# A hybrid decoder layer on eight cores: the SSD tile's epilogue moved into the next tile

## The chip, the cores and the metric

The kernel runs on all 8 cores of one Trainium2 chip. Each core runs the same program on its own share of the tokens, with no exchange between cores. The metric is the device time of one execution in microseconds (us), that of the slowest core. Five engines matter: TensorE (PE in the profile), VectorE (DVE), ScalarE (ACT), GpSimd (POOL) and SyncE (SP, which here only issues DMAs). Each works through its own instructions in order, and they meet at semaphores.

## What is computed

One layer of a decoder, on four prompts of 2048 tokens and on 128 short decode streams of 8 tokens. The part that the change touches is the SSD mixer (a chunked state-space scan), in chunks of 128 tokens:

```python
xdt = x * dt                                   # (tokens, 32 heads, 64)
da_cs = cumsum(dt * a)                         # inside the chunk
decay = exp(where(mask, da_cs[t] - da_cs[s], -inf))
y_diag = einsum(cb * decay, xdt)               # cb = C_t . B_s
y_off  = einsum(C, state_in) * exp(da_cs)
state  = state_in * exp(total) + einsum(B, xdt * exp(total - da_cs))
y = y_diag + y_off + d_skip * x
y = y * silu(z)
y = y * rsqrt(mean over each of 4 groups of 512 (y*y) + EPS) * norm_w
```

Its result is half of the input of the output projection `w_out`; a gated MLP gives the other half. After that come a norm, a residual, a convolutional FFN, and a norm and residual again.

## The kernel before

Each core goes through two *lite* groups (4 and 3 tiles of 128 tokens, in which only the SSD state is carried forward) and then three *full* groups: two of 4 prompt tiles, and one of one prompt tile and one sample tile (16 decode streams of 8 tokens). For a full group the phases follow one another, each closed by `S.barrier`: `phase0` (norm and transpose into `hT`), `gate_phase`, `ssd_phase`, `wout_phase`, `up_phase`, `down_phase`. A barrier makes every engine wait for the last instruction of every other and for the last DMA of every channel.

Inside `ssd_phase` the projection `ssd_inproj` comes first, then `ssd_scalars`, and then the loop over the tiles with `ssd_tile`. Nothing schedules the instructions: each engine's order is the order in which the Python code adds them, and a small tracker sets waits wherever two touch the same buffer (for PSUM, the same bank). `ssd_tile` for a full tile does this:

* On POOL `xdt` (x times dt) and `xdtd` (that times a decay), both 128 x 2048.
* On PE the product of B and C (`psum_f<-t_CT,t_BT`), copied to `cbT` by ACT, and four matmuls of the state copy `Sb` (`psum_f<-t_Sb,t_CT`), which DVE scales into the output buffer `ysb`.
* Eight head groups in a loop of three steps, staggered by hand. `stA(k)`: POOL makes a pair of operands `rhsUh`, `rhsUl` (two sets, by k modulo 2) and PE does three matmuls into PSUM bank 4 or 5. `stB(k)`: DVE adds into `Eh`, ACT takes the exponential into `E4` (shown as `t_E`). `stC(k)`: DVE multiplies by `cbT` into `Lh`, PE does four matmuls (`psum_f<-t_xdt,t_Lh`), and after each odd k DVE adds 512 columns to `ysb`.
* The state update: DVE scales `St`, PE does four matmuls `psum_f<-t_xdtd,t_Bt` in two banks, DVE adds each to `St`, ACT copies `St` to `Sb`.
* The epilogue: three operations of 128 x 2048 on POOL (`tmp` = D times x; `ysb` += `tmp`; `ysb` *= `sz`), four squares with sums on ACT, the reciprocal root, four scalings on ACT into `ynb` (which is the buffer `xdtd`), 16 transposes on PE, and 16 small operations on ACT that scale by the norm weight into `mixT`.

`ysb` and `tmp` exist once. After the tiles, `ws.end_phase` issues on POOL the first weight transfer of the next phase (`t_wslot<-w_out`), and the barrier follows.

The sample tile puts `sample_states` ahead of its head groups: 16 stream states of 1 MB are loaded into two buffers `sj` by SP, used and updated, and stored.

Of the kernel before, what the change touches and what calls it, by code (L numbers as in the profile page):

```python
# [324 lines left out]
def build(dbg_stop=10 ** 9):  # L325
# [41 lines left out]
    with contextlib.ExitStack() as es:  # L367
# [342 lines left out]
        def ssd_tile(i, t, full, L):  # L710
# [20 lines left out]
            ysb = L.get("ysb")  # L731
            if full:
# [48 lines left out]
                for k in range(10):  # L781
                    if k < 8:
                        stA(k)
                    if 0 <= k - 1 < 8:
                        stB(k - 1)
                    if 0 <= k - 2 < 8:
                        stC(k - 2)
            if True:
                if kind == "p":
                    K.tt(St[:, :].rearrange("p (h q) -> p h q", q=64), St[:, :].rearrange("p (h q) -> p h q", q=64),  # L790
                         b3(etot), ALU.mult)
                    for g in range(4):
                        bu = bank(g % 2)
                        K.mm(bu, L["Bt"][:, i, g * 128:(g + 1) * 128], xdtd[:, g * 512:(g + 1) * 512])
                        K.tt(St[:, g * 512:(g + 1) * 512], St[:, g * 512:(g + 1) * 512], bu, ALU.add)
                    K.cp(Sb[:, :], St[:, :], eng="act")

            if full:
                tmp = L["tmp"]
                K.tt(tmp[:, :].rearrange("p (h q) -> p h q", q=64), xs3, b3(dsk), ALU.mult, eng=PENG)  # L800
                K.tt(ysb[:, :], ysb[:, :], tmp[:, :], ALU.add, eng=PENG)
                K.tt(ysb[:, :], ysb[:, :], L["sz"][:, i, :], ALU.mult, eng=PENG)
                ssq4 = sm[:, 7, i, 0:4]
                for g in range(4):
                    K.act(tmp[:, g * 512:(g + 1) * 512], ysb[:, g * 512:(g + 1) * 512], AF.Square,
                          accum=ssq4[:, g:g + 1])
                r4 = sm[:, 7, i, 4:8]
                K.rsqrt(r4, ssq4, 1.0 / 512, EPS)
                ynb = L["ynb"]
                for g in range(4):  # L810
                    K.act(ynb[:, g * 512:(g + 1) * 512], ysb[:, g * 512:(g + 1) * 512], AF.Identity, scale=r4[:, g:g + 1])
                for half in range(2):
                    for c in range(8):
# [545 lines left out]
```

How the kernel before makes its waits and increments, by code:

```python
        def run(e, engobj):  # L193
            waited = {}
            for o in self.ops[e]:
                for d in o.deps.values():
                    if d.is_dma:
                        sem = sem_chan[d.chan]
                        val = d.sigval
                        if d.chan == "const":
                            val = 16 * self.chan_count["const"]
                        key = "c" + d.chan
                    else:
                        sem = sem_eng[d.eng]
                        val = d.sigval
                        key = "e" + d.eng
                    if val <= 0:
                        continue
                    if waited.get(key, 0) < val:
                        engobj.wait_ge(sem, val)
                        waited[key] = val
                if o.fn is None:
                    continue
                ins = o.fn(engobj)
                if o.is_dma:
                    ins.then_inc(sem_chan[o.chan], 16)
                elif o.signal:
                    ins.then_inc(sem_eng[e], 1)
```

## Time and profile before

| | us |
|---|---|
| median of 2 runs | 4123.96 (4122.61 to 4125.31) |
| the profiled execution, its own time | 4117.69 |
| its span on the slowest core (core 5) | 4116.1 |
| spans of the 8 cores | 4036.7 to 4116.1 |

The page of the profile gives the busy time of each engine over the span. The timeline lists an engine's instructions in order of time, with start, duration, and in square brackets the idle time ahead of it and what ended it. Three stretches hold the tiles of the full groups on core 5: about 691 to 872 us, 1970 to 2151 us and 3219 to 3456 us; all else is phases that the change does not touch.

### The profile page before, as it was taken

To read this page: it belongs to the slowest core of one execution; us is meant where nothing else is said; L and a number is where in the kernel's file an instruction comes from. 1 tells how busy PE (TensorE), PEld (TensorE's weight loads), DVE (VectorE), ACT (ScalarE), POOL (GpSimd) and SP (SyncE) were. 2 spreads that over 40 slices of the span, in tenths; PEclk is the share of its full clock that TensorE was granted. 3 is DMA by queue.
4 is the path that set the end of the run, shared out by engine and by line. 5 is a ranking of instruction groups with operands and counts; after the bars stand their busy time and mean duration, and the time that the engine had idled before them with its cause. 6 is when DMAs were issued, how large, how long until landed. Compare 5 with 4: busy or idle time off the path is not lost.

```text
span 4116.1 us, 49005 instructions; the slowest of 8 cores (4036.7 to 4116.1 us)
## 1 busy us (share of the span) xinstructions
PE 2723.9 (66%) x16714; PEld 1627.7 (40%) x16714; DVE 1634.4 (40%) x3681; ACT 903.5 (22%) x1883; POOL 774.5 (19%) x501
## 2 busy tenths in 40 slices
PE   4565787466599893789449399896466434456655
PEld 2242343146244572344118244385244102344444
DVE  3764227410576302126530377600224552066610
ACT  1223212320222102412330222201221222021100
POOL 0302003840111110000770111010000503011110
PEclk9786998568799996899559699998678556777778
DMA  7585876069799996958119699999879366999999
GB/s 126 69 135 106 118 104 84 1 79 136 130 144 144 136 145 174 143 82 125 21 21 123 143 142 144 143 140 145 186 132 143 74 239 110 162 138 143 143 145 162
DMA packets 666725, 512.30 MB, mean 124 GB/s; under 512 B 17136, under 2 KB 652272, under 8 KB 652656
## 3 DMA queue, kind: packets, MB, share of 16 engines
q0 software_dynamic: 649488, 392.84, 77.0%
q1 hardware_dynamic: 16992, 116.33, 7.9%
q8 instruction: 137, 2.24, 0.2%
q14 instruction: 108, 0.88, 0.1%
HBM read 858.92 MB, written 43.05 MB: 219 GB/s over the span
## 4 chain that ended last, share of the span: by engine, by line
PE 45%; DMA 24%; DVE 9%; issue 8%; ACT 6%; POOL 5%; another core or an unknown queue 2%; DVEq 0%; ACTq 0%; SPq 0%; POOLq 0%
PE psum_f L269 42%; DMA t_wx<-w_down 7%; DMA t_wslot<-w_in 5%; POOL t_ysb L292 2%; DMA t_wslot<-w_out 2%; PE psum_b L272 2%; DMA t_wslot<-w_down 2%; DVE t_acc L307 1%; DMA t_wx<-w_up 1%; DMA t_wslot<-w_up 1%; POOL t_rhsUl L292 1%; DMA o_sst_s<-t_sj 1%; DMA t_wx<-w_in 1%; DVE t_St L292 1%
## 5 line engine op out<-in xcount | busy, mean ns | idle before, releaser
L269 PE MATMUL psum_f<-t_hT,t_wx 128*128 128x512 bf16 (+2 forms) x3456 | 668.2, 356 | 94.0 <-DMA t_wx<-w_up 60.0
L269 PE MATMUL psum_f<-t_hT,t_wslot 128*128 128x512 bf16 (+2 forms) x3328 | 653.1, 359 | 92.2 <-DMA t_wslot<-w_in 34.4
L269 PEld LDWEIGHTS psum_f<-t_hT,t_wx 128*128 128x128 bf16 x3456 | 347.3, 102 | 402.3 <-issue 110.3
L269 PEld LDWEIGHTS psum_f<-t_hT,t_wslot 128*128 128x128 bf16 x3328 | 337.0, 103 | 387.9 <-issue 112.2
L307 DVE SCALAR_TENSOR_TENSOR t_fa<-t_fr,t_fcw,t_fa 128x512 f32<-128x512 f32 (+1 forms) x528 | 301.3, 612 | 0.0
L269 PE MATMUL psum_f<-t_wslot,t_hT 128*128 128x512 bf16 (+1 forms) x1120 | 234.0, 372 | 64.6 <-DMA t_wslot<-w_in 21.3
L307 DVE SCALAR_TENSOR_TENSOR t_p5y<-t_fo,t_small,t_nfo_sb 128x2048 f32<-128x2048 f32 x10 | 23.5, 2350 | 566.0 <-DMA t_nfo_sb<-nfo 557.8
L269 PE MATMUL psum_f<-t_wx,t_actT 128*128 128x256 bf16 x1672 | 203.7, 287 | 60.8 <-DMA t_wx<-w_down 60.6
L322 POOL DMA_DIRECT2D t_wslot<-w_in x49 | 56.1, 1145 | 955.8 <-PE psum_f L269 659.1
L307 DVE SCALAR_TENSOR_TENSOR t_p3m<-t_mo,t_small,t_nmo_sb 128x2048 f32<-128x2048 f32 x10 | 23.5, 2351 | 497.1 <-DMA t_nmo_sb<-nmo 488.9
L269 PEld LDWEIGHTS psum_f<-t_wx,t_actT 128*128 128x128 bf16 x1672 | 170.4, 103 | 93.3 <-issue 66.0
L322 POOL DMA_DIRECT2D t_wx<-w_up x84 | 96.3, 1153 | 587.6 <-issue 254.8
L307 DVE SCALAR_TENSOR_TENSOR t_acc<-t_raw,t_scw,t_acc 128x512 f32<-128x512 f32 (+2 forms) x336 | 195.3, 635 | 0.0
L272 PE MATMUL psum_b<-t_identb,t_p0xs 128*128 128x128 bf16 x272 | 31.7, 309 | 224.6 <-DVE t_p0xs L300 224.6
L269 PEld LDWEIGHTS psum_f<-t_wslot,t_hT 128*128 128x128 bf16 x1120 | 102.8, 103 | 195.1 <-issue 95.3
L269 PE MATMUL psum_f<-t_wx,t_mixT 128*128 128x256 bf16 x1280 | 151.4, 283 | 42.4 <-DMA t_wx<-w_out 42.3
L269 PE MATMUL psum_f<-t_wslot,t_mixT 128*128 128x256 bf16 x1280 | 149.6, 282 | 43.7 <-DMA t_wslot<-w_out 28.9
L315 ACT COPY t_fr<-psum_f 128x512 f32<-128x512 f32 (+1 forms) x264 | 124.5, 472 | 241.1 <-PE psum_f L269 241.1
L269 PE MATMUL psum_f<-t_wslot,t_actT 128*128 128x256 bf16 x1144 | 139.0, 286 | 45.5 <-DMA t_wslot<-w_down 38.9
L289 ACT ACTIVATE t_fgg<-t_fa 128x512 f32<-128x512 f32 (+1 forms) x132 | 73.8, 559 | 426.6 <-DVE t_fa L307 426.6
L269 PEld LDWEIGHTS psum_f<-t_wx,t_mixT 128*128 128x128 bf16 x1280 | 129.5, 102 | 64.0 <-issue 44.4
L269 PEld LDWEIGHTS psum_f<-t_wslot,t_mixT 128*128 128x128 bf16 x1280 | 129.1, 101 | 63.8 <-issue 44.9
(177 smaller groups left out, 3620.0 us busy)
## 6 DMA issues: line engine op xcount, KB each, us to landing
t_wslot<-w_in POOLq DMA_DIRECT2D x46, 2048.0 KB, 16.8
t_wx<-w_up POOLq DMA_DIRECT2D x84, 1024.0 KB, 51.2
t_wslot<-w_up POOLq DMA_DIRECT2D x48, 1024.0 KB, 51.5
t_wx<-w_down POOLq DMA_DIRECT2D x28, 1408.0 KB, 41.5
t_wx<-w_in POOLq DMA_DIRECT2D x18, 2048.0 KB, 43.5
t_wslot<-w_down POOLq DMA_DIRECT2D x20, 1408.0 KB, 43.2
t_wslot<-w_out POOLq DMA_DIRECT2D x12, 2048.0 KB, 28.4
t_wx<-w_out POOLq DMA_DIRECT2D x12, 2048.0 KB, 45.5
```

Of the source, the lines that this page charges most:

```text
L269: return self.S.add("pe", lambda e: e.matmul(out, lhsT, rhs, start=start, stop=stop), rd, [out])
L272: return self.S.add("pe", lambda e: e.transpose(out, in_, ident), [in_, ident], [out])
L289: return self.S.add("act", lambda e: e.activation(out, in_, func, **kw), rd, wr)
L292: return self.S.add(eng, lambda e: e.tensor_tensor(out, a, b, op), [a, b], [out])
L307: return self.S.add(eng, lambda e: e.scalar_tensor_tensor(out, a, s, b, op0, op1), rd, [out])
L315: return self.S.add("act", lambda e: e.copy(out, a), [a], [out])
L322: return self.S.add(eng, lambda e: e.dma_start(out=out, in_=in_), [in_], [out], chan=chan)
```

## The change

Four things are done. The state update becomes a function that in a full tile is called before the head groups and no longer after them. The epilogue becomes a closure that `ssd_tile` returns; the next tile calls it inside its head-group loop at k = 3, ahead of `stA(3)`, and the last tile's is called after the loop over tiles. For that the output buffer exists twice, the second one and `ynb` lying in `hT`, which is free by then. The 16 scalings on ACT after the transposes become two operations of 128 x 1024 on DVE. (Two DMA channels get other names and debugging code goes; neither moves an instruction.)

```diff
-        def ssd_tile(i, t, full, L):
+        def ssd_tile(i, t, full, L, pending=None):
...
-            ysb = L.get("ysb")
+            ysb = L["ysb2"][i % 2] if full else None
+            def state_update():
+                if kind == "p":
+                    K.tt(St[:, :].rearrange("p (h q) -> p h q", q=64), St[:, :].rearrange("p (h q) -> p h q", q=64),
+                         b3(etot), ALU.mult)
+                    for g in range(4):
+                        bu = bank(g % 2)
+                        K.mm(bu, L["Bt"][:, i, g * 128:(g + 1) * 128], xdtd[:, g * 512:(g + 1) * 512])
+                        K.tt(St[:, g * 512:(g + 1) * 512], St[:, g * 512:(g + 1) * 512], bu, ALU.add)
+                    K.cp(Sb[:, :], St[:, :], eng="act")
...
                     sample_states(i, t, L, da, ecs)
+                state_update()
...
                 for k in range(10):
+                    if k == 3 and pending is not None:
+                        pending()
                     if k < 8:
                         stA(k)
...
+            def epilogue():
...
+                    for half in range(2):
+                        for c in range(8):
+                            cc = half * 8 + c
+                            K.tr(psb[:, half, c * 128:(c + 1) * 128], ynb[:, cc * 128:(cc + 1) * 128], identb[:, :])
+                        K.tt(BIG["mixT"][:, 16 + half * 8:16 + half * 8 + 8, tc0:tc0 + 128],
+                             psb[:, half, :].rearrange("p (c t) -> p c t", t=128),
+                             mk(snw[:, half * 8:half * 8 + 8], [(1, 8), (0, 128)]), ALU.mult)
+            return epilogue
...
-                    L["ysb"] = pb("ysb", [128, 2048])
+                    L["ysb2"] = [pb("ysb", [128, 2048]),
+                                 hT[:, 0:8, :].rearrange("p a b -> p (a b)").bitcast(F32)]
                     L["tmp"] = pb("tmp", [128, 2048], F32 if has_s else BF16)
-                    L["ynb"] = L["xdtd"]
+                    L["ynb"] = hT[:, 8:12, :].rearrange("p a b -> p (a b)")
...
+                pend = None
                 for i, t in enumerate(tiles):
-                    ssd_tile(i, t, full, L)
+                    pend = ssd_tile(i, t, full, L, pend)
...
+                if pend is not None:
+                    pend()
```

POOL's order, in the kernel before, where the first full tile ends and the second begins:

```order
L292 TENSOR_TENSOR t_rhsUh<-t_Ubp,t_dah 128x512
L292 TENSOR_TENSOR t_rhsUl<-t_Ubp,t_dah 128x512
L292 TENSOR_TENSOR t_tmp<-t_xs,t_h 128x2048
L292 TENSOR_TENSOR t_ysb<-t_ysb,t_tmp 128x2048
L292 TENSOR_TENSOR t_ysb<-t_ysb,t_sz 128x2048
L292 TENSOR_TENSOR t_xdt<-t_xs,t_sm 128x2048
L292 TENSOR_TENSOR t_xdtd<-t_xdt,t_sm 128x2048
```

The same three epilogue operations in the changed kernel, where they stand in the middle of the second tile, between its third and its fourth pair of operands:

```order
L292 TENSOR_TENSOR t_rhsUl<-t_Ubp,t_dah 128x512
L292 TENSOR_TENSOR t_tmp<-t_xs,t_h 128x2048
L292 TENSOR_TENSOR t_ysb<-t_ysb,t_tmp 128x2048
L292 TENSOR_TENSOR t_ysb<-t_ysb,t_sz 128x2048
L292 TENSOR_TENSOR t_rhsUh<-t_Ubp,t_dah 128x512
```

They have gone past `xdt`, `xdtd` and three pairs of the next tile. On PE, the start of the second tile in the kernel before, with the state update's matmuls (`t_xdtd,t_Bt`) and the transposes (L272) of the tile ahead in front of it:

```order
L269 MATMUL psum_f<-t_xdt,t_Lh 128x64 x12
L269 MATMUL psum_f<-t_xdtd,t_Bt 128x512 x4
L272 MATMUL psum_b<-t_identb,t_xdtd 128x128 x16
L269 MATMUL psum_f<-t_CT,t_BT 128x128 x4
L269 MATMUL psum_f<-t_Sb,t_CT 128x512 x4
L269 MATMUL psum_f<-t_rhsUh,t_onesb 128x512
```

And in the changed kernel; each three rows that begin with `t_rhsUh` are one `stA`:

```order
L269 MATMUL psum_f<-t_Sb,t_CT 128x512 x4
L269 MATMUL psum_f<-t_xdtd,t_Bt 128x512 x4
L269 MATMUL psum_f<-t_rhsUh,t_onesb 128x512
L269 MATMUL psum_f<-t_rhsUl,t_onesb 128x512
L269 MATMUL psum_f<-t_Mnbp,t_identb 128x512
L269 MATMUL psum_f<-t_rhsUh,t_onesb 128x512
L269 MATMUL psum_f<-t_rhsUl,t_onesb 128x512
L269 MATMUL psum_f<-t_Mnbp,t_identb 128x512
L269 MATMUL psum_f<-t_rhsUh,t_onesb 128x512
L269 MATMUL psum_f<-t_rhsUl,t_onesb 128x512
L269 MATMUL psum_f<-t_Mnbp,t_identb 128x512
L269 MATMUL psum_f<-t_xdt,t_Lh 128x64 x4
L272 MATMUL psum_b<-t_identb,t_hT 128x128 x16
```

The tile's own state update now stands ahead of its first `stA`, and the 16 transposes of the tile before stand between `stC(0)` and `stA(3)`. On DVE the two new operations stand ahead of `stB(2)`, that is ahead of the third `Eh` (the difference, with what stands around it; the second tile's output buffer shows as `t_hT`):

```order
+L292 TENSOR_TENSOR t_Eh<-psum_f,t_sm 128x512 x2
+L292 TENSOR_TENSOR t_Lh<-t_E,t_cbT 128x512
+L292 TENSOR_TENSOR t_mixT<-psum_b,t_vec 128x8x128 x2
+L292 TENSOR_TENSOR t_Eh<-psum_f,t_sm 128x512
+L292 TENSOR_TENSOR t_Lh<-t_E,t_cbT 128x512
+L292 TENSOR_TENSOR t_hT<-t_hT,psum_f 128x512
```

So what waits for the third `Eh` now also waits for the transposes.

## Rows read from the trace of the kernel before

**Rows 1.** The page: the span, and busy time of each engine.

```profile
span 4116.1 us, 49005 instructions; the slowest of 8 cores (4036.7 to 4116.1 us)
...
PE 2723.9 (66%) x16714; PEld 1627.7 (40%) x16714; DVE 1634.4 (40%) x3681; ACT 903.5 (22%) x1883; POOL 774.5 (19%) x501
```

**Rows 2.** Busy time by stretch: the first full group's tiles (columns in the first line).

```profile
core 5: us, PE busy (x) PEld busy (x) DVE busy (x) ACT busy (x) POOL busy (x), PEclk, DMA share, GB/s
690.80:863.00 172.20, 80.61 (x324) 26.95 (x324) 87.17 (x121) 60.92 (x139) 152.83 (x85) 0.54 0.04 5
```

**Rows 3.** Timeline of POOL, first two full tiles, operand pairs left out (start, duration, engine).

```profile
695.21 3.62 POOL L292 TENSOR_TENSOR t_xdtd<-t_xdt,t_sm 128x2048 bf16<-128x2048 bf16 x1 [0.69 <-DVE t_sm L292]
...
715.66 3.80 POOL L292 TENSOR_TENSOR t_tmp<-t_xs,t_h 128x2048 bf16<-128x2048 bf16 x1
721.60 5.92 POOL L292 TENSOR_TENSOR t_ysb<-t_ysb,t_tmp 128x2048 f32<-128x2048 f32 x1 [2.14 <-DVE t_ysb L292]
727.66 4.05 POOL L292 TENSOR_TENSOR t_ysb<-t_ysb,t_sz 128x2048 f32<-128x2048 f32 x1
731.67 3.62 POOL L292 TENSOR_TENSOR t_xdt<-t_xs,t_sm 128x2048 bf16<-128x2048 bf16 x1
738.54 3.62 POOL L292 TENSOR_TENSOR t_xdtd<-t_xdt,t_sm 128x2048 bf16<-128x2048 bf16 x1 [3.25 <-ACT t_mixT L289]
...
759.00 3.80 POOL L292 TENSOR_TENSOR t_tmp<-t_xs,t_h 128x2048 bf16<-128x2048 bf16 x1
```

**Rows 4.** Timeline of POOL, the end of the first full group's tiles.

```profile
861.66 1.74 POOL L322 DMA_DIRECT2D t_wslot<-w_out  x1
880.70 5.03 POOL L322 DMA_DIRECT2D t_wx<-w_out  x3 [17.30 <-DMA t_wslot<-w_out]
```

**Rows 5.** Timeline of DVE and PE, last head groups and state update of the first full tile.

```profile
718.38 1.69 DVE L292 TENSOR_TENSOR t_Lh<-t_E,t_cbT 128x512 bf16<-128x512 bf16 x2
...
719.88 0.71 PE L269 MATMUL psum_f<-t_xdt,t_Lh 128*128 128x64 bf16 x8 [2.82 <-DVE t_Lh L292]
...
720.70 0.69 DVE L292 TENSOR_TENSOR t_ysb<-t_ysb,psum_f 128x512 f32<-128x512 f32 x1 [0.63 <-PE psum_f L269]
721.31 2.28 DVE L292 TENSOR_TENSOR t_St<-t_St,t_sm 128x2048 f32<-128x2048 f32 x1
...
724.60 1.18 PE L269 MATMUL psum_f<-t_xdtd,t_Bt 128*128 128x512 bf16 x2 [3.15 <-DVE t_St L292]
```

**Rows 6.** Timeline of PE and DVE, transposes and the start of the second tile.

```profile
735.97 2.42 PE L272 MATMUL psum_b<-t_identb,t_xdtd 128*128 128x128 bf16 x16 [10.19 <-ACT t_xdtd L289]
...
738.19 0.63 PE L269 MATMUL psum_f<-t_CT,t_BT 128*128 128x128 bf16 x4
...
741.09 1.29 DVE L292 TENSOR_TENSOR t_ysb<-psum_f,t_sm 128x512 f32<-128x512 f32 x2 [0.31 <-ACT t_mixT L289]
```

**Rows 7.** Timeline of PE, first and third matmul of the first tile's stA(0).

```profile
700.63 0.63 PE L269 MATMUL psum_f<-t_rhsUh,t_onesb 128*128 128x512 bf16 x1
...
701.49 0.63 PE L269 MATMUL psum_f<-t_Mnbp,t_identb 128*128 128x512 bf16 x1
```

**Rows 8.** Instructions on the tile hT (duration ns min/median/max, first and last start).

```profile
L292 DVE TENSOR_TENSOR t_hT<-psum_b,t_vec x54: 1211/1220/1225, 27.4 to 3619.6; 128x1024 bf16<-128x1024 bf16 x54
```

**Rows 9.** Timeline of DVE in a lite group, a state scaling beside POOL's xdtd.

```profile
176.26 4.37 DVE L292 TENSOR_TENSOR t_St<-t_St,t_sm 128x2048 f32<-128x2048 f32 x1 [2.09 <-ACT t_Sb L315]
```

**Rows 10.** Timeline of POOL and DVE, third full group (prompt tile, then sample tile).

```profile
3243.82 3.79 POOL L292 TENSOR_TENSOR t_tmp<-t_xs,t_h 128x2048 f32<-128x2048 bf16 x1
...
3267.41 3.62 POOL L292 TENSOR_TENSOR t_xdtd<-t_xdt,t_sm 128x2048 bf16<-128x2048 bf16 x1 [3.20 <-ACT t_mixT L289]
...
3275.90 2.29 DVE L292 TENSOR_TENSOR t_sj<-t_sj,t_Ej 128x2048 f32<-128x2048 f32 x1 [15.17 <-ACT t_sjb L315]
...
3417.80 1.04 POOL L292 TENSOR_TENSOR t_rhsUh<-t_Ubs,t_dah 128x512 bf16<-128x512 bf16 x1 [142.80 <-PE psum_f L269]
...
3431.13 3.80 POOL L292 TENSOR_TENSOR t_tmp<-t_xs,t_h 128x2048 f32<-128x2048 bf16 x1
...
3437.00 4.49 POOL L292 TENSOR_TENSOR t_ysb<-t_ysb,t_tmp 128x2048 f32<-128x2048 f32 x1 [2.07 <-DVE t_ysb L292]
```

More of the change, by code:

```diff
@@ L787, in ssd_tile @@
                         stC(k - 2)
[L788 to L791, printed above, removed]
-                    for g in range(4):
[L793 to L813, printed above, removed]
-                        cc = half * 8 + c
-                        K.tr(psb[:, half, c * 128:(c + 1) * 128], ynb[:, cc * 128:(cc + 1) * 128], identb[:, :])
-                    for c in range(8):
-                        cc = half * 8 + c
-                        K.act(BIG["mixT"][:, 16 + cc, tc0:tc0 + 128], psb[:, half, c * 128:(c + 1) * 128], AF.Identity,
-                              scale=snw[:, cc:cc + 1])
@@ new lines, in ssd_tile @@
+            if not full:
+                state_update()
+                return None
+            def epilogue():
+                    tmp = L["tmp"]
+                    K.tt(tmp[:, :].rearrange("p (h q) -> p h q", q=64), xs3, b3(dsk), ALU.mult, eng=PENG)
+                    K.tt(ysb[:, :], ysb[:, :], tmp[:, :], ALU.add, eng=PENG)
+                    K.tt(ysb[:, :], ysb[:, :], L["sz"][:, i, :], ALU.mult, eng=PENG)
+                    ssq4 = sm[:, 7, i, 0:4]
+                    for g in range(4):
+                        K.act(tmp[:, g * 512:(g + 1) * 512], ysb[:, g * 512:(g + 1) * 512], AF.Square,
+                              accum=ssq4[:, g:g + 1])
+                    r4 = sm[:, 7, i, 4:8]
+                    K.rsqrt(r4, ssq4, 1.0 / 512, EPS)
+                    ynb = L["ynb"]
+                    for g in range(4):
+                        K.act(ynb[:, g * 512:(g + 1) * 512], ysb[:, g * 512:(g + 1) * 512], AF.Identity, scale=r4[:, g:g + 1])
+                    for half in range(2):
[5 more added lines that the diff above has]
+                             mk(snw[:, half * 8:half * 8 + 8], [(1, 8), (0, 128)]), ALU.mult)
@@ L822, in sample_states @@
             sm = L["sm"]
-            ysb = L.get("ysb")
+            ysb = L["ysb2"][i % 2]
             xdtd = L["xdtd"]
```

6 lines of the change are left out of this document (2 added, 4 removed).

## The prediction

> **What bounds the kernel now.** I read the page first. Over the whole span PE is the busiest engine and POOL works 19% of it [rows 1], so nothing that shortens POOL's work seems worth much. The average hides the stages. The busy time by stretch shows the tiles of the first full group, 172.2 us, with POOL busy for 152.8 of it (89%), DVE for half and PE for 47% at a granted clock of 0.54 [rows 2]: there POOL sets the pace. Its timeline shows how. From the end of the eighth operand pair of one tile (the start of `tmp`, 715.66) to that of the next (759.00) is 43.34 us [rows 3]; I call this the period, and the point itself Z, and give times as Z+. In it POOL works for about 38 us and waits twice: 2.14 us ahead of the addition to `ysb`, for DVE's last head group, and 3.25 us ahead of `xdtd`, whose buffer the epilogue holds until PE has transposed it. The addition takes 5.92 us; the same one in the sample tile takes 4.49 [rows 3, 10]. The full groups have 4, 4 and 2 tiles, so 7 tiles have a predecessor: 6 prompt tiles and the sample tile.
>
> The end of a group matters too. The last multiplication of the epilogue ends where the weight transfer is issued, 861.66, and the next phase begins with its landing: POOL's next issue, 880.70, had waited 17.30 us for it [rows 4]. So what follows the multiplication on ACT and PE is covered there, and a group ends with POOL.
>
> **What the change takes off POOL.** The 3.25 us go, since `ynb` leaves `xdtd`. The 2.14 us go in the tiles with a successor, since the epilogue comes a third of a tile later; the group's last tile keeps them. The addition falls to 4.5 us everywhere, because the state scaling (2.28 us on DVE, begun at 721.31, just ahead of POOL's addition at 721.60) no longer lies beside it [rows 5]. Together 6.8 us for each period and 1.5 for each group's end.
>
> The row for this shows who pays: `Lh` on DVE began at 718.38 during `tmp`, took 1.69 us for two, and the first can only have ended after `tmp` did (719.46); a state scaling begun beside `xdtd` took 4.37 us in place of 2.28 [rows 3, 5, 9]. One engine waits for the other's whole instruction. The Trainium skill (SBUF — State Buffer, Who interferes with whom) says the same: a DVE operation with two SBUF inputs and a GpSimd one that reads SBUF exclude each other for the whole instruction, and the earlier one wins. By that rule a scaling moved beside the operand pairs delays POOL once by its own length, where POOL, as shown below, would wait anyway; if instead the slowdown went wherever the scaling goes and stayed on the path, the 1.5 us of all 10 tiles would be no gain and the sum would be 15 us higher.
>
> **What it adds: the start of a tile.** PE now has the four state matmuls ahead of `stA(0)`, and they need DVE's scaling and its additions. In the row order: PE ends the old tile's last head group at 719.88 + 0.71 = Z+4.9; from the start of `t_CT,t_BT` to the end of the four scalings into `ysb` it takes 742.38 - 738.19 = 4.2 us, so Z+9.1 [rows 5, 6]. The state scaling and its matmuls take from 721.31 to 725.78, 4.5 us [rows 5], so PE is free at Z+13.7. The first matmul of `stA(0)` takes 0.6 us [rows 7] and frees the operand of the third pair at Z+14.3. POOL has meanwhile done `xdt` and `xdtd` (Z+7.3) and two pairs. A pair costs (759.00 - 742.16)/8 = 2.1 us [rows 3], so Z+11.5, or Z+13.6 with the scaling's lock of 2.1 us. It starts the third pair at 14.3 where it could have at 11.5: 2.8 us lost. In a group's first tile `xdtd` ends at 698.83 and the pairs before ran without a gap, the third from about 703.0. Now DVE's scalings into `ysb` end at 701.6 (2.8 us after `xdtd`, from the same kind of instruction), the state matmuls 4.5 us later, and the pair starts at 706.9: 4.0 us lost. Between nothing (were PE waiting for something else) and the 4.5 us of the whole update, I take 2.8 and 4.0.
>
> **What it adds: the middle of a tile.** The third pair ends at Z+16.4. POOL then does `tmp` (3.8), gives way to one `Lh` (0.4), and does the addition (4.5) and the multiplication (4.05): T = Z+29.1. Nothing else of the tile runs beside it, for PE's next instructions are the transposes, and DVE's next are the two operations on them. From the end of the multiplication (731.71) to that of the transposes it takes 738.39 - 731.71 = 6.7 us [rows 3, 6]. Only then does PE do `stA(3)`, whose first matmul frees the buffer for POOL's sixth pair at T+7.3. POOL had done the fourth and fifth at T+4.1 (two sets of buffers): 3.2 us lost. DVE's two operations into `mixT` are new; the nearest row is the same form into `hT`, 1.22 us each [rows 8], so the second ends at T+8.0. Then `Eh` (0.6 us to the next), `Lh`, which waits for POOL's operation in progress (T+9.8), four matmuls (0.4 to 0.5), the addition to `ysb` (0.69 [rows 5]) and beside it `stA(4)`, whose first matmul ends at T+10.9. The seventh pair waits for that (1.5 us lost) and runs to T+13.0; in the same manner `stA(5)` gives the last pair at T+13.4 (0.4 lost), and it ends at T+15.5. That is the next Z: a period of 29.1 + 15.5 = 44.6 us, 1.3 more than now. The 16 operations that leave ACT were covered, since a group's end is POOL's and inside a group PE was through before them; I cost them at nothing, and were they on the path they would bring back about 3 us for each group.
>
> **The third group.** Before, the sample tile's first state scaling started at 3275.90, 32.1 us after Z (3243.82) and 8.5 us after `xdtd` began. Now `xdtd` begins at Z+3.6, and with 0.5 us for the new order the scaling comes at Z+12.6, 19.5 us sooner, while Z is 4.0 us later [rows 10]. The 16 states run as they do, by their transfers. POOL's third pair comes at 3417.8 - 19.5 + 4.0 = 3402.3; then come 2.4 us for the pair, 12.4 for the epilogue that was left over, and 15.5: Z = 3432.6 where it was 3431.1, 1.5 us more, and its own end is unchanged.
>
> **The sum.** Two groups of 4.0 + 3 x 1.3 - 1.5 = 6.4 us, and 1.5: 14.3 us more. The profiled execution took 4117.7, which gives 4132.0. The median of the runs shown is 6.3 us above that execution; for half of it I say **4135 us**.
>
> **Rivals.**
> *A, POOL no longer waits* (7%). The pipeline does what its form suggests: the period is POOL's work alone, 7.3 + 16.8 + 3.8 + 0.4 + 4.5 + 4.05 = 36.9 us, 6.4 less than now, six times; two ends give 3.0, and the third group 7.5 (no 4.0 and no 5.0 of stalls). That is 49 less: 4069 us. For it speaks that POOL is busy 89% of the stretch [rows 2]; against it that PE takes its instructions in order and the transposes need the whole epilogue first.
> *B, the refill stays slow* (15%). After the transposes the pairs come at the round of PE, DVE and ACT (matmuls 0.4, addition 0.7, `Eh` 0.7, `Lh` up to 1.3 with the wait for POOL) of about 3.3 us, not at 2.1, to the end of the tile. From T+7.3 that costs 5 us in each of the 7 tiles: 35 more, 4167 us. It decides where Z minus T passes 18 us. Against it: DVE has only some 2 us of work for each pair, and in the rows before the loop kept POOL's pace.
> *C, the state update costs nothing* (15%). PE gets its matmuls done while POOL makes the first pairs. Then 3 x 4.0 and 6 x 2.8 go, 29 us: 4103 us. For it: PE is half idle; against it: DVE cannot start the scaling before Z+9.1.
>
> My forecast has 60%; 3% is left for something else, such as a change in the weight transfers of other phases. A measurement of this kernel can tell about 2% from no change, here 82 us. For slower by that each of the 7 tiles would have to lose 12 us, which no row bears, and even A stays under it for faster. So faster 2%, within 2% 95%, slower 3%. The range goes from below C to just short of B, 4095 to 4162 us.
>
> **What would show it.** On POOL: no wait ahead of `xdtd`; one of about 1 to 3 us ahead of the third pair in each full tile; one of about 3 ahead of the sixth and a smaller one ahead of the seventh; the addition at 4.5 us; a period of 44 to 45 us. On PE: a wait of some 12 us ahead of the transposes, where it is 10.19 now [rows 6]. In the third group: the first state scaling 15 us earlier, the group's last transfer no earlier. The forecast is wrong if the third pair starts without a wait, if the period is under 42 or over 47 us, or if the phases outside the tiles differ by more than a few us.

## The result

The changed kernel is slower, by a little: the ratio of its time to that of the kernel before, taken on the same chip, is **1.0122 [1.0093, 1.0152]**. On the 4120.9 us that the kernel before took there that is about 50 us more (38 to 63), so about 4171 us; the forecast was 14 us more, 4135, and a range up to 4162. It is inside the 2% that were called "within", and outside the range. (The medians of all runs, 4182.9 and 4120.9 us, include disturbed ones; the ratio does not.)

| | before | after |
|---|---|---|
| profiled execution, its own time | 4117.7 us | 4144.9 us |
| spans of the 8 cores, mean | 4075.5 us | 4115.5 us |
| first group's tiles, mean of the 8 cores | 170.8 us | 190.4 us |
| second group's tiles | 170.8 us | 190.8 us |
| third group's tiles | 224.6 us | 231.5 us |
| sum of the three | 566.2 us | 612.7 us |

A group's tiles are measured on POOL, from the start of its first `xdt` to the issue of `t_wslot<-w_out`. The three stretches grow by 46.5 us. The cores' spans grow by 40.0 us in the mean of one execution each (all that lies outside the tiles is 6.5 us shorter), and the timed ratio says 50, from 38 to 63. So the loss lies in the tiles, and what is left over is within the scatter of single executions.

The page of the kernel after, span and busy times:

```profile
span 4143.3 us, 48641 instructions; the slowest of 8 cores (4084.1 to 4143.3 us)
...
PE 2697.7 (65%) x16565; PEld 1630.3 (39%) x16714; DVE 1682.4 (41%) x3701; ACT 861.4 (21%) x1723; POOL 772.8 (19%) x501
```

Nothing in it tells where 40 us went: POOL's busy time is even 2 us shorter than in [rows 1]. The busy time by stretch of the kernel after, for the first group's tiles on core 5 (the core that [rows 2] show; from here on all rows are of core 5):

```profile
core 5: us, PE busy (x) PEld busy (x) DVE busy (x) ACT busy (x) POOL busy (x), PEclk, DMA share, GB/s
678.59:868.85 190.26, 73.26 (x324) 27.23 (x324) 102.92 (x127) 47.28 (x87) 149.48 (x84) 0.59 0.01 2
```

POOL does 149.5 us of work, 3 less than in [rows 2], but in 190.3 us: it is busy for 79% where it was for 89%. The whole loss is waiting on POOL. Its timeline in the kernel after shows where it waits (the second and third pair of the first tile, then the first period, from 707.43 to 754.69, and the start of the next):

```profile
689.57 3.09 POOL L292 TENSOR_TENSOR t_rhsUl<-t_Ubp,t_dah 128x512 bf16<-128x512 bf16 x1
...
694.52 1.04 POOL L292 TENSOR_TENSOR t_rhsUh<-t_Ubp,t_dah 128x512 bf16<-128x512 bf16 x1 [1.86 <-PE psum_f L269]
...
712.24 3.62 POOL L292 TENSOR_TENSOR t_xdt<-t_xs,t_sm 128x2048 bf16<-128x2048 bf16 x1 [4.81 <-PE psum_f L269]
716.01 5.61 POOL L292 TENSOR_TENSOR t_xdtd<-t_xdt,t_sm 128x2048 bf16<-128x2048 bf16 x1
...
727.57 3.61 POOL L292 TENSOR_TENSOR t_tmp<-t_xs,t_h 128x2048 bf16<-128x2048 bf16 x1
731.32 4.05 POOL L292 TENSOR_TENSOR t_ysb<-t_ysb,t_tmp 128x2048 f32<-128x2048 f32 x1
735.52 4.05 POOL L292 TENSOR_TENSOR t_ysb<-t_ysb,t_sz 128x2048 f32<-128x2048 f32 x1
...
746.77 1.04 POOL L292 TENSOR_TENSOR t_rhsUh<-t_Ubp,t_dah 128x512 bf16<-128x512 bf16 x1 [3.21 <-PE psum_f L269]
...
750.18 1.04 POOL L292 TENSOR_TENSOR t_rhsUh<-t_Ubp,t_dah 128x512 bf16<-128x512 bf16 x1 [1.37 <-PE psum_f L269]
...
752.66 1.04 POOL L292 TENSOR_TENSOR t_rhsUh<-t_Ubp,t_dah 128x512 bf16<-128x512 bf16 x1 [0.26 <-PE psum_f L269]
...
760.20 3.62 POOL L292 TENSOR_TENSOR t_xdt<-t_xs,t_sm 128x2048 bf16<-128x2048 bf16 x1 [5.51 <-PE psum_f L269]
```

The waits of 3.21, 1.37 and 0.26 us are those that the prediction named. The 4.81 and 5.51 us ahead of `xdt`, and an `xdtd` of 5.61 us where [rows 3] have 3.62, are new. The DVE and PE rows beside them, from the timeline of the kernel after:

```profile
711.72 0.37 PE L269 MATMUL psum_f<-t_xdt,t_Lh 128*128 128x64 bf16 x4 [0.67 <-DVE t_Lh L292]
...
715.87 2.28 DVE L292 TENSOR_TENSOR t_St<-t_St,t_sm 128x2048 f32<-128x2048 f32 x1
...
727.95 3.52 DVE L292 TENSOR_TENSOR t_Lh<-t_E,t_cbT 128x512 bf16<-128x512 bf16 x1
...
743.78 2.42 PE L272 MATMUL psum_b<-t_identb,t_hT 128*128 128x128 bf16 x16 [11.80 <-ACT t_hT L289]
745.08 2.45 DVE L292 TENSOR_TENSOR t_mixT<-psum_b,t_vec 128x1024 bf16<-128x1024 bf16 x2 [13.62 <-PE psum_b L272]
...
758.08 0.41 DVE L292 TENSOR_TENSOR t_Lh<-t_E,t_cbT 128x512 bf16<-128x512 bf16 x1
```

The old tile's last four matmuls on `xdt` end at 712.09, and POOL's next `xdt` begins at 712.24. The buffer `xdt` exists once; POOL may not write the next tile's values before PE has read the old ones for the last time. The state scaling begins at 715.87, 0.14 us ahead of `xdtd`, and `xdtd` takes 2.0 us longer.

The end of the first group (POOL and DVE, kernel after):

```profile
850.52 3.62 POOL L292 TENSOR_TENSOR t_tmp<-t_xs,t_h 128x2048 bf16<-128x2048 bf16 x1
850.76 3.66 DVE L292 TENSOR_TENSOR t_Lh<-t_E,t_cbT 128x512 bf16<-128x512 bf16 x1
...
859.83 0.69 DVE L292 TENSOR_TENSOR t_hT<-t_hT,psum_f 128x512 f32<-128x512 f32 x1 [0.63 <-PE psum_f L269]
860.66 4.05 POOL L292 TENSOR_TENSOR t_hT<-t_hT,t_tmp 128x2048 f32<-128x2048 f32 x1 [6.52 <-DVE t_hT L292]
864.86 4.05 POOL L292 TENSOR_TENSOR t_hT<-t_hT,t_sz 128x2048 f32<-128x2048 f32 x1
868.85 1.74 POOL L322 DMA_DIRECT2D t_wslot<-w_out  x1
```

The addition waits 6.52 us for DVE, where it waited 2.14 in [rows 3]. An `Lh` of an earlier head group began just after `tmp` and took 3.66 us, instead of the 0.41 that one takes with POOL idle (758.08, above). The three head groups behind it were late by that. From `tmp` to the issue it takes 18.33 us, where it took 16.00.

The third group (timeline of the kernel after, DVE's first state scaling of the sample tile, then POOL):

```profile
3244.78 2.79 DVE L292 TENSOR_TENSOR t_sj<-t_sj,t_Ej 128x2048 f32<-128x2048 f32 x1 [1.26 <-ACT t_sjb L315]
...
3383.10 1.04 POOL L292 TENSOR_TENSOR t_rhsUh<-t_Ubs,t_dah 128x512 bf16<-128x512 bf16 x1 [133.64 <-PE psum_f L269]
...
3423.14 4.49 POOL L292 TENSOR_TENSOR t_hT<-t_hT,t_tmp 128x2048 f32<-128x2048 f32 x1 [6.51 <-DVE t_hT L292]
...
3431.77 1.74 POOL L322 DMA_DIRECT2D t_wslot<-w_out  x1
```

The third pair comes 180.8 us after the group's first `xdt` (3202.26), where it came after 198.7 (3417.80 - 3219.14, the start of that `xdt`): 17.8 sooner, since the states start sooner (their first scaling, counted from the same point, 14.2 us sooner). Then the epilogue that is left over and the pairs take 16.6 of it back, and the end waits 6.51 us where it waited 2.07 [rows 10].

### The profile page after: what moved, and what is told of

The parts are those of the page before. It is cut to its first block, busy times and chain, and to the rows that moved or that the text cites. A ratio compares the mean times of both kernels' runs of the same rounds, so it can differ in the third digit from the quotient of the medians.

```text
span 4143.3 us, 48641 instructions; the slowest of 8 cores (4084.1 to 4143.3 us)
## 1 busy us (share of the span) xinstructions
PE 2697.7 (65%) x16565; PEld 1630.3 (39%) x16714; DVE 1682.4 (41%) x3701; ACT 861.4 (21%) x1723; POOL 772.8 (19%) x501
## 4 chain that ended last, share of the span: by engine, by line
PE 45%; DMA 22%; DVE 11%; issue 9%; ACT 6%; POOL 5%; another core or an unknown queue 2%; DVEq 0%; ACTq 0%; SPq 0%; POOLq 0%
PE psum_f L269 42%; DMA t_wx<-w_down 5%; DMA t_wslot<-w_in 4%; DMA t_wslot<-w_up 4%; DMA t_wslot<-w_out 2%; DMA t_wslot<-w_down 2%; PE psum_b L272 2%; DVE t_St L292 1%; DVE t_acc L307 1%; DMA t_wx<-w_in 1%; POOL t_ysb L292 1%; POOL t_hT L292 1%; PE psum_b L269 1%; DVE t_sj L292 1%
## 5 line engine op out<-in xcount | busy, mean ns | idle before, releaser
L269 PE MATMUL psum_f<-t_hT,t_wx 128*128 128x512 bf16 (+2 forms) x3407 | 666.7, 357 | 88.1 <-DMA t_wx<-w_up 50.4
L272 PE MATMUL psum_b<-t_identb,t_p0xs 128*128 128x128 bf16 x272 | 31.7, 311 | 225.5 <-DVE t_p0xs L300 225.5
L269 PE MATMUL psum_f<-t_wslot,t_mixT 128*128 128x256 bf16 x1280 | 149.4, 282 | 44.1 <-DMA t_wslot<-w_out 30.0
## 6 DMA issues: line engine op xcount, KB each, us to landing
t_wslot<-w_up POOLq DMA_DIRECT2D x48, 1024.0 KB, 50.4
t_wx<-w_in POOLq DMA_DIRECT2D x18, 2048.0 KB, 42.6
```

Source lines behind the costliest of these rows:

```text
L269: return self.S.add("pe", lambda e: e.matmul(out, lhsT, rhs, start=start, stop=stop), rd, [out])
L272: return self.S.add("pe", lambda e: e.transpose(out, in_, ident), [in_, ident], [out])
```

## The experiments

The first theory drawn from these rows (S in the texts on record) was that the missing copy of `xdt` makes the loss. Its rival R puts the loss on the state update, which now stands at the start of a tile. Later texts have L, that DVE and POOL shut each other out of instructions with operands in SBUF, and that this decides what a removed wait is worth, against S2, that buffers and the order of instructions explain everything without it. All results in one table; lengths are means of the 8 cores, in us, and "sum" is the change of the three groups together against before. Period is Z to Z, the shortest and the longest of the three in the first group on core 5.

| kernel | groups of 4 tiles | third | period | sum | ratio to before |
|---|---|---|---|---|---|
| before | 170.8, 170.8 | 224.6 | 43.3 | | |
| after | 190.4, 190.8 | 231.5 | 47.3 to 48.0 | +46.5 | 1.0122 [1.0093, 1.0152] |
| e1_xdt2 | 192.1, 192.3 | 232.1 | 46.3 to 49.5 | +50.3 | 1.0101 [1.0080, 1.0122] |
| e2_state_late | 195.8, 196.6 | 233.9 | 49.7 to 50.5 | +60.1 | 1.0155 [1.0097, 1.0214] |
| e3_before_state_early | 173.8, 173.4 | 225.6 | 43.4 to 43.5 | +6.6 | 0.9998 [0.9972, 1.0025] |
| e4_before_ynb | 161.7, 162.0 | 225.1 | 40.3 | -17.4 | 0.9986 [0.9947, 1.0025] |
| e6_xdt2_quarters | 179.2, 179.5 | 227.6 | 43.4 to 45.9 | +20.1 | 1.0069 [1.0039, 1.0098] |
| e5_split | 157.0, 156.9 | 217.5 | 38.2 to 38.4 | -34.8 | 0.9924 [0.9901, 0.9947] |
| e7_split_quarters | 164.7, 164.7 | 206.0 | 41.1 to 41.3 | -30.8 | 0.9932 [0.9911, 0.9953] |
| e8_before_quarters | 167.3, 167.1 | 221.7 | 41.8 to 42.1 | -10.1 | 0.9971 [0.9930, 1.0012] |
| e9_state_k2 | 190.3, 189.6 | 230.4 | 48.0 to 48.3 | +44.1 | one execution |
| e10_block | 173.0, 172.5 | 225.5 | 42.3 to 42.6 | +4.8 | one execution |
| e11_mix_act | 188.2, 188.4 | 228.4 | 46.8 to 47.9 | +38.8 | one execution |

For the nine kernels with an interval, the sum over the tiles lies in it or at its edge (1% is 41 us). The tiles explain the whole times, and a group's length, which scatters by about 1 us, tells more than the whole time does: the intervals of e1, e2 and e6 overlap that of the kernel after, so those three are told from it by their tiles alone. The last three are judged by the tiles too.

### e1_xdt2: a second xdt in the changed kernel

```diff
-            xdt, xdtd = L["xdt"], L["xdtd"]
+            xdt, xdtd = (L["xdt2"][i % 2] if full else L["xdt"]), L["xdtd"]
...
+                    L["xdt2"] = [L["xdt"], hT[:, 12:16, :].rearrange("p a b -> p (a b)")]
```

> The changed kernel with one more thing: xdt exists twice (the second in a free part of hT), so POOL need not wait for PE's last head-group matmul before it writes the next tile's xdt. Theory S (the single xdt buffer): the wait of 4.8 to 5.5 us ahead of xdt goes, the one ahead of the third operand pair (about 3 us) that was forecast comes back, and the period falls from 47.9 to about 44.6 us; a group of four tiles, from the first xdt to the w_out transfer, falls from 190.3 to about 181 us, and the kernel is about 24 us faster than the changed one, 0.6% over the kernel before. Rival R (the state update placed early is the cost): xdt's wait only moves; the period stays at 47 us or more and the time within 5 us of the changed kernel's.

The wait ahead of `xdt` is gone, and the groups of four are not shorter but 1.7 and 1.5 us longer. The timeline of this kernel (the second tile's `xdt` shows as `t_hT`; the last row is the third pair of the third tile):

```profile
718.11 3.79 POOL L292 TENSOR_TENSOR t_hT<-t_xs,t_sm 128x2048 bf16<-128x2048 bf16 x1
...
720.31 5.63 DVE L292 TENSOR_TENSOR t_Lh<-t_E,t_cbT 128x512 bf16<-128x512 bf16 x2
...
722.04 3.62 POOL L292 TENSOR_TENSOR t_xdtd<-t_hT,t_sm 128x2048 bf16<-128x2048 bf16 x1
...
726.08 0.37 PE L269 MATMUL psum_f<-t_xdt,t_Lh 128*128 128x64 bf16 x4 [3.39 <-DVE t_Lh L292]
...
735.27 1.04 POOL L292 TENSOR_TENSOR t_rhsUh<-t_Ubp,t_dah 128x512 bf16<-128x512 bf16 x1 [5.44 <-PE psum_f L269]
...
784.78 1.04 POOL L292 TENSOR_TENSOR t_rhsUh<-t_Ubp,t_dah 128x512 bf16<-128x512 bf16 x1 [8.44 <-PE psum_f L269]
```

POOL now begins `xdt` at Z, while DVE still has two `Lh` of the old tile to do. They take 5.63 us in place of 0.8: the first ends with POOL's `xdt`, the second with `xdtd`. The old tile's last matmuls begin at Z+8.0 (718.11 to 726.08), where in the kernel after they begin at Z+4.3 (707.43 to 711.72). All that PE and DVE do at the start of the new tile is late by 3.7 us, and POOL stands before its third pair for 5.44 us, where in the kernel after it did not stand there at all. In this first period that still costs less than what was saved: 46.3 us against 47.3. The loss comes in the two later ones. There four `Lh` are open at Z and not two, the wait ahead of the third pair is 8.44 us (784.78), and the period is 49.4 and 49.5 us against 47.9 and 48.0. So S named a real wait and had its worth wrong: without the wait POOL runs into DVE's work and holds up what it will wait for. R's numbers for this run did come out, a period of 47 us or more and a time like that of the kernel after; whether its cause did is for e2 and e3 to tell. The Trainium skill (SBUF — State Buffer, Who interferes with whom) puts it so: "A DVE instruction with two SBUF inputs contends with a GpSimd instruction that reads SBUF", and "Issue order, not op shape, decides who blocks". By that rule the 5.63 us are two waits for whole POOL operations, and the trace agrees, for the second `Lh` ends at 725.94, 0.28 us after `xdtd`.

### e2_state_late and e3_before_state_early: the state update alone

e2 puts the state update of the changed kernel back to the tile's end; e3 moves it to the tile's start in the kernel before. The edit of e2:

```diff
                     sample_states(i, t, L, da, ecs)
-                state_update()
...
+            state_update()
             if not full:
-                state_update()
                 return None
```

> The changed kernel with the state update back behind the head groups; the pending epilogue, the second output buffer and the two DVE operations stay. Theory S: xdt still waits 5.5 us for PE, and now xdtd waits for the state matmuls too (they read xdtd), so the period rises from 47.9 to about 50.6 us and a group of four to about 195 us; the time is 5 to 10 us over the changed kernel's. Rival R: with the state update out of the start of the tile the period falls to 43 to 45 us, a group to about 175 to 180, and the time is 20 us or more under the changed kernel's.

> The kernel before with the state update alone placed ahead of the head groups. Theory S: it costs 4.0 us in a group's first tile, about 1.4 us ahead of the third pair in the others, and gives back 1.4 us in each addition to ysb, which no longer meets the state scaling; a group of four goes from 170.9 to about 173 us, the time stays within 0.2% of before. Rival R: it alone costs most of the 19.5 us, a group of 185 us or more, the time 0.8% over before.

e2 has the longest tiles of all: 5 to 6 us for a group of four more than after. POOL waits twice at the start of a tile (timeline of e2):

```profile
716.09 3.62 POOL L292 TENSOR_TENSOR t_xdt<-t_xs,t_sm 128x2048 bf16<-128x2048 bf16 x1 [4.80 <-PE psum_f L269]
724.19 3.62 POOL L292 TENSOR_TENSOR t_xdtd<-t_xdt,t_sm 128x2048 bf16<-128x2048 bf16 x1 [4.48 <-PE psum_f L269]
```

With the state update behind the head groups, PE reads the old `xdtd` last of all, and POOL waits for that too. In its place the lock on `xdtd` goes, 5.61 to 3.62 us: 4.48 - 1.99 = 2.5 us for a period, and 50.4 - 47.9 = 2.5 us is what the second period grew (the three grew by 2.4 to 2.6). e3 makes a group of four 2.8 us longer than before: 4.0 in the first tile (28.8 against 24.86 us to Z), and next to nothing in the others (43.5 against 43.3), because the addition goes from 5.92 to 4.05 us as the state scaling leaves it, and the scaling holds one operation of a pair for 3.09 us instead. At the group's end, where no pair follows, 1.8 us are won. R falls twice over: the early state update costs about 3 us for a group in the kernel before, and saves 5 in the changed one.

### e4_before_ynb: the buffer alone

```diff
-                    L["ynb"] = L["xdtd"]
+                    L["ynb"] = hT[:, 8:12, :].rearrange("p a b -> p (a b)")
```

> The kernel before with ynb alone moved out of xdtd into hT. Both theories: the 3.25 us wait ahead of xdtd goes and nothing takes its place, since the wait for PE's last reader of xdt and xdtd is covered by the epilogue on POOL; the period falls from 43.34 to 40.1 us, a group of four from 170.9 to about 161.1, the time by about 22 us (ratio 0.9945). Against that: the third operand pair waits for PE, which has the transposes and the state product ahead of stA(0); then the period stays above 41.5 us.

The wait of 3.25 us ahead of `xdtd` [rows 3] goes and nothing takes its place; the period falls from 43.3 to 40.3 and the group by 9 us. S and R both forecast this, so it does not part them. For the whole kernel the 17 us cannot be told from none.

### e6_xdt2_quarters: what the lock costs

To see whether the length of POOL's operations is what hurts DVE in e1, `xdt` and `xdtd` are made in four operations of 512 columns each, all else as in e1.

```diff
+            for g in range(4):
+                K.tt(q3(xdt, g), q3(xs_i, g), b3q(dt, g), ALU.mult, eng=PENG)
+            for g in range(4):
+                K.tt(q3(xdtd, g), q3(xdt, g), b3q(dte, g), ALU.mult, eng=PENG)
```

> The changed kernel with the second xdt buffer of e1, and xdt and xdtd each made by four POOL operations of 512 columns in place of one of 2048. Theory L (the lock): in e1 the wait ahead of xdt went, but the last two Lh operations of a tile then met xdt and xdtd back to back on POOL and each waited for a whole one (5.63 us for the two), so the next tile started as late as before. With pieces of about 1 us each Lh waits under 1 us: the last head-group matmul comes at about Z+5 and not Z+8.3, the wait ahead of the third pair falls from 5.4 to about 3 us, the period from 49.4 to about 45 us, a group of four from 192 to about 180 (the end of the group, where tmp is still one operation, stays at 18 us after Z). Rival S2 (the buffers and the in-order queues alone, POOL and DVE do not hold each other up): a period of 49 us and a group of 192 us, whatever the size of the pieces.

The timeline of e6, the same place as in e1:

```profile
706.61 4.40 POOL L292 TENSOR_TENSOR t_hT<-t_xs,t_sm 128x512 bf16<-128x512 bf16 x4
...
708.82 2.48 DVE L292 TENSOR_TENSOR t_Lh<-t_E,t_cbT 128x512 bf16<-128x512 bf16 x2
...
711.44 0.37 PE L269 MATMUL psum_f<-t_xdt,t_Lh 128*128 128x64 bf16 x4 [0.81 <-DVE t_Lh L292]
```

The same two `Lh` now wait for a quarter each: 2.48 us. The last matmuls begin at Z+4.8 (706.61 to 711.44) and not at Z+8.0, and the group is 13 us shorter than e1's, although POOL's own work grew (4.40 and 4.22 us in place of 3.79 and 3.62). 1.7 of the 13 us are in the first tile, the rest in the periods. Work, buffers and order are those of e1; what changed is the length of POOL's operations. Quarters also let other engines wait for a part of `xdt` or `xdtd` only, but `Lh` reads neither of them, so that cannot be what shortens it. That shows L.

### e9_state_k2: the lock on xdtd alone

In the changed kernel the state update moves from ahead of `stA(0)` to ahead of `stA(2)`, away from `xdtd`.

```diff
                     sample_states(i, t, L, da, ecs)
-                state_update()
...
                 for k in range(10):
+                    if k == 2:
+                        state_update()
```

> The changed kernel with one thing moved: the state update stands after the first two stA, at k = 2, and not ahead of stA(0), so PE's order no longer holds the third pair. Theory L: the wait of 1.9 us ahead of the third pair in a group's first tile goes, but the state scaling meets one of POOL's operations wherever it is, and the wait for xdt (5.5 us) stays; first tile from 28.8 to about 27 us, period 47 to 48 us, a group of four about 188. Rival R: the update ahead of stA(0) is the main cost; the period falls under 45 us, a group to 178.

The timeline of e9:

```profile
716.80 3.62 POOL L292 TENSOR_TENSOR t_xdt<-t_xs,t_sm 128x2048 bf16<-128x2048 bf16 x1 [5.54 <-PE psum_f L269]
720.56 3.62 POOL L292 TENSOR_TENSOR t_xdtd<-t_xdt,t_sm 128x2048 bf16<-128x2048 bf16 x1
...
728.12 3.10 POOL L292 TENSOR_TENSOR t_rhsUh<-t_Ubp,t_dah 128x512 bf16<-128x512 bf16 x1
```

`xdtd` is back at 3.62 us, but the scaling now meets a pair, which takes 3.10 in place of 1.03: the lock's 2 us moved and were not saved. Period and group stay as in the kernel after. The first tile did gain 1.6 us, and the periods gave 1.2 of it back on core 5.

### e11_mix_act: the two new operations on DVE

Sixteen operations on ACT, as in the kernel before, in place of the two on DVE.

```diff
-                        K.tt(BIG["mixT"][:, 16 + half * 8:16 + half * 8 + 8, tc0:tc0 + 128],
-                             psb[:, half, :].rearrange("p (c t) -> p c t", t=128),
-                             mk(snw[:, half * 8:half * 8 + 8], [(1, 8), (0, 128)]), ALU.mult)
+                        for c in range(8):
+                            cc = half * 8 + c
+                            K.act(BIG["mixT"][:, 16 + cc, tc0:tc0 + 128], psb[:, half, c * 128:(c + 1) * 128], AF.Identity,
+                                  scale=snw[:, cc:cc + 1])
```

> The changed kernel with its 2 DVE operations into mixT undone to the 16 on ACT. DVE has 2.4 us less in front of the third Eh, ACT 4.2 us more in front of its exponential. The forecast had put no price on this part: period 47 to 48 us, a group of four within 2 us of 190.4. If the two DVE operations are part of the loss, the period falls by their 2.4 us to 45.5.

2.3 us shorter for a group, just outside the 2 us that were expected, and the periods fall by 0.1 to 0.5 us and not by 2.4: this part of the change is not where the loss is, and if anything costs a little.

### e5_split and e10_block: a pipeline that pays

e5 keeps the idea and mends what the rows showed: two `xdt`; `tmp` at the end of its own tile; the state update at k = 2, and behind it the old tile's addition and multiplication (in the sample tile these stand ahead of `sample_states`); and the part on ACT and PE (squares, root, scaling, transposes, the scalings into `mixT` by ACT) in six pieces, one after each step from k = 4 on.

```diff
+                    if k == 2:
+                        state_update()
+                        if kind == "p" and pending is not None:
+                            pending[0]()
...
+                    if pending is not None and k >= 4:
+                        pending[1](k - 4)
```

In e10 the last part is one block, at k = 4:

```diff
-                    if pending is not None and k >= 4:
-                        pending[1](k - 4)
+                    if pending is not None and k == 4:
+                        for n in range(6):
+                            pending[1](n)
```

> A version of the changed kernel in which no engine is to stand still for the epilogue: with the second xdt buffer; tmp at its own tile's end; the state update after the first two stA; the addition and multiplication of the tile before on POOL ahead of the third pair; the squares, scalings, transposes and 16 ACT operations in six pieces, one after each of the steps k = 4 to 9. If the stalls of the changed kernel come from the transposes and ACT work standing as one block in front of stA(3), the period falls to about 38.5 us (POOL's work of some 36 and 2 for the state scaling), a group of four to about 155 us, the third group's end comes 5 us sooner than before's, and the time is about 35 us under the kernel before (0.99). Theory L adds: the last Lh operations still meet tmp and xdt back to back, and the state scaling may meet the addition, so the period can stay at 40 to 41 us, a group at 162.

> The version e5_split with one thing undone: what the epilogue does on ACT and PE stands as one block after the step k = 4, not in six pieces. If the block is what costs (the exponentials and the operand matmuls queue behind some 10 us of it, with two buffers of slack), POOL waits ahead of a pair again, 5 to 8 us in all, the period goes from 38.3 to about 44 us and a group of four from 157 to about 175. If not, the period stays under 40 us and what e5_split gained over the changed kernel came from POOL's order alone.

The busy time by stretch of e5, its first group, and the timeline of POOL over its first period (pairs left out):

```profile
689.39:846.41 157.02, 76.98 (x324) 28.11 (x324) 103.17 (x121) 58.59 (x135) 151.87 (x85) 0.55 0.04 5
```

```profile
716.69 3.62 POOL L292 TENSOR_TENSOR t_tmp<-t_xs,t_h 128x2048 bf16<-128x2048 bf16 x1
720.26 3.80 POOL L292 TENSOR_TENSOR t_hT<-t_xs,t_sm 128x2048 bf16<-128x2048 bf16 x1
724.21 3.62 POOL L292 TENSOR_TENSOR t_xdtd<-t_hT,t_sm 128x2048 bf16<-128x2048 bf16 x1
...
732.14 4.06 POOL L292 TENSOR_TENSOR t_ysb<-t_ysb,t_tmp 128x2048 f32<-128x2048 f32 x1
736.34 5.93 POOL L292 TENSOR_TENSOR t_ysb<-t_ysb,t_sz 128x2048 f32<-128x2048 f32 x1
...
755.13 3.79 POOL L292 TENSOR_TENSOR t_tmp<-t_xs,t_h 128x2048 bf16<-128x2048 bf16 x1
```

POOL is busy for 151.87 of 157.02 us, 97%; there is no wait in the period, only locks (5.93 for 4.05). 14 us for a group less than before, and in the whole 31 us less: **0.9924 [0.9901, 0.9947], which beats both kernels**. e10 has the same work in the same buffers and is 16 us longer for a group. In a period it waits at one place (timeline of e10):

```profile
753.83 1.04 POOL L292 TENSOR_TENSOR t_rhsUh<-t_Ubp,t_dah 128x512 bf16<-128x512 bf16 x1 [4.29 <-PE psum_f L269]
```

The transposes wait for the whole chain on ACT, and PE, which takes its instructions in order, does no `stA` meanwhile. Of the 42.3 to 42.6 us of e10's period 4.0 to 4.3 are this wait, and that is the difference to e5's 38.2 to 38.4. It makes 12.5 of the 16 us. The rest is at the group's end, 18.2 against 14.8 us, where the addition waits 6.38 us for DVE's last head group and in e5 2.81.

### e7_split_quarters and e8_before_quarters: are quarters better everywhere?

e7 is e5 with all long POOL operations in quarters; e8 is e4 (the kernel before with its own `ynb`) with the same.

```diff
-            K.tt(tmp[:, :].rearrange("p (h q) -> p h q", q=64), xs3, b3(dsk), ALU.mult, eng=PENG)
+            for g in range(4):
+                K.tt(q3(tmp, g), q3(xs_i, g), b3q(dsk, g), ALU.mult, eng=PENG)
```

> e5_split with xdt, xdtd, tmp, addition and multiplication each in four operations of 512 columns. Theory L: nothing then waits longer than about 1 us for the other engine; period about 38 us, a group of four about 152 us, and faster than e5_split by what the lock cost there. Rival S2: 20 more POOL operations per tile at some 0.1 us each and nothing in return, 1 to 2 us per tile slower than e5_split.

> The kernel before with ynb in hT (as e4) and its five long POOL operations in four pieces of 512 columns each, the addition and the multiplication piece by piece. Nothing is pipelined across tiles. Theory L: the wait of 2.1 us ahead of the addition goes (three quarters of ysb are ready long before), Lh no longer waits for the whole of tmp, so the period falls from e4's 40.3 to about 38 us and a group of four to about 153 us: as good as the pipelined version with none of its order. Rival S2: only the 2.1 us go, and 1 to 2 us come back in fixed costs; a period of 39.5 to 40 us.

No: 164.7 against e5's 157.0, and 167.3 against e4's 161.7. In e8, from the timeline of POOL:

```profile
715.16 3.20 POOL L292 TENSOR_TENSOR t_ysb<-t_ysb,t_tmp 128x512 f32<-128x512 f32 x1
...
743.81 1.04 POOL L292 TENSOR_TENSOR t_rhsUh<-t_Ubp,t_dah 128x512 bf16<-128x512 bf16 x1 [1.37 <-PE psum_f L269]
```

The wait of 2.1 us ahead of the first addition is gone, but the quarters' own cost is as large (`tmp` 4.40 in place of 3.79, `xdt` and `xdtd` 8.0 together in place of 7.4, and the addition and multiplication 11.85 in place of 10.1), a quarter still meets the state scaling (3.20 for 1.15), and a wait of 1.37 us comes up later. L's forecast for e8, a period of 38 us, missed by 4, and S2's 39.5 to 40 by 2. For e7 L had forecast a period of 38 and a group of 152 us, faster than e5; it came out at 41.1 to 41.3 and 164.7, and S2's 1 to 2 us more for a tile was too little as well. e5 had no wait left that shorter operations could have taken away, and the 15 more operations of each tile (five become twenty; the text on record says 20 more) cost 2.9 us for a period. So L says where an operation is held up, but it does not say that shorter operations are faster. e7's third group was 11.5 us shorter than e5's, and no run here shows why; the whole kernels, 0.9932 and 0.9924, cannot be told apart.

## The prediction against the result, step by step

**What binds: right.** POOL's chain sets the pace and a group ends with it; the whole loss is POOL's waiting, and the other phases show none (3509 us before and 3503 after, in the mean of the cores).

**Waits taken off: right.** There is no wait ahead of `xdtd`, none ahead of the addition inside a group (but for 0.49 us in the third period), and the addition takes 4.05 us where 4.5 was forecast.

**First tile of a group: right.** Forecast 4.0 us later; measured 28.84 against 24.86, which is 3.98 (a wait of 1.86 and a pair held by the state scaling for 2.05, the row at 689.57).

**The middle of a tile: right.** Waits ahead of the sixth, seventh and last pair 3.21, 1.37 and 0.26 us, forecast 3.2, 1.5 and 0.4; from T to Z 15.1 us (739.57 to 754.69), forecast 15.5. PE stands 11.80 us ahead of the transposes, forecast 12.

**The start of an inner tile: the step that failed.** The prediction let POOL do "`xdt` and `xdtd` (Z+7.3) and two pairs" from Z on. It had, a few sentences earlier, PE ending the old tile's last head group at Z+4.9, and did not ask who reads what POOL is about to write. The epilogue that stood between the pairs and `xdt` had kept them apart: in the kernel before `xdt` begins 16.0 us after Z (731.67 - 715.66), far behind the last reading of the old one. Those 16 us were taken away without counting what they covered, so the wait ahead of `xdt` was put at nothing, and it measured 4.8 us and then 5.5. So from Z to T it is 32.1 us and not 29.1: 4.8 for `xdt`'s wait and 2.0 for the lock on `xdtd`, less 2.8 for the wait ahead of the third pair, which does not arise when POOL is that late, and less about 1.0 in small terms (0.7 in the epilogue, 0.3 in the pairs). The period is 47.3, then 47.9 and 48.0, since later waits are 5.5. Three periods cost 13.1 us more than before, forecast 3.9: that is 9.2 us in each of two groups. The lock was seen, and its place was wrong: the prediction put the state scaling beside the pairs and called its 2 us covered; the delay of `xdt` brought `xdtd` to it.

**The end of a group: the second step that failed.** Forecast 1.5 us shorter; measured 2.3 longer in the groups of four (18.33 against 16.00) and 4.3 longer in the third (18.8 against 14.5), where "its own end is unchanged" was said. The slow refill leaves four `Lh` to DVE at Z where it was two, and `tmp` falls on the first of them. The addition did become shorter by 1.9 us in the groups of four (in the third it was 4.49 us before and after), and the wait ahead of it longer by 4.4.

**The sum.** For a group of four 4.0 + 13.1 + 2.3 = 19.4 us, forecast 6.4. Third group 6.9 in the mean of the cores, forecast 1.5; 4.3 of that are the end. Together 46.

**The rivals.** A fell: POOL waits more, not less. C fell by the first tile, and by e3. B's time, 4167, is near to what came, but its place is not: by the prediction it holds where Z minus T passes 18, and that is 15.1. A sum can be right for a reason that is wrong; the timeline tells the two apart. Two of the prediction's own signs of being wrong were seen: a period over 47 us, and, in the prompt tiles behind a group's first, a third pair that starts without a wait.

**The size of the loss to its causes.** That `xdt`'s wait was the missed term is read from the rows, but e1 shows that the loss does not go with the wait: remove it and the lock costs as much at another place. e6 shows that the lock is what does it. What the missing buffer costs alone therefore has no single number. The 11 us for a group by which e6 beats the kernel after belong to the second buffer and the short operations together; no run has the short operations without the buffer.

**What stays open.** Where the last few us of the 50 are, if there are any beside the 46 in the tiles: the interval does not tell. Nor does any run tell why the third group's length differs by up to 9 us between cores of one execution. On core 5 that group grew by 3.0 us and not by 6.9: its end took 4.3 more, and the way to its last Z 1.2 less. The spread is in the sample tile: between cores it takes from 181 to 190 us from Z to Z in either kernel.

## What to carry to other kernels

When work is moved away from between a buffer's last reading and its next writing, list every buffer that exists once on that stretch and compare the two times: what was a distance becomes a wait. A stage that was put into the loop of the next tile as one block stopped the in-order engine that it passes through from refilling the one that sets the pace; cut into pieces that fit between the steps it did not (e10 against e5, 16 us for a group). And, as e1 shows, removing a wait is worth only what the engine does not then take from another through a lock: look at which short operations of the other engine it now runs into.

## What the runs showed of the hardware

* A DVE operation with both inputs in SBUF (`Lh`) that begins behind one on POOL ends only after it: 3.52 and 3.66 us beside a `tmp` of 3.6, where it takes 0.41 alone; two of them 5.63 beside long operations, 2.48 beside quarters (e1, e6). It holds the other way round too: `xdtd` 5.61 for 3.62, and a pair's operation 3.10 for 1.03, when a scaling of 2.28 us began first. That taking away a wait of 4.8 to 5.5 us makes the tiles longer (e1 against after, 1.5 to 1.7 us for a group), because a wait of 5.4 to 8.4 comes up behind it, was not expected.
* On POOL four operations of 128x512 bf16 take 4.0 to 4.6 us (e6, e7, e8), one of 128x2048 3.6 to 3.8.
* An f32 addition of 128x2048 took 4.05 us with `tmp` in bf16 and 4.49 with `tmp` in f32 (first and third group). So of the fall from 5.92 to 4.05 that the prediction put at 1.4 us, all 1.9 were the lock.
